# A decoder layer's expert stage: eight lanes of twelve tiles in place of six of sixteen, and residual buffers in the home of the scattered rows

### What does this kernel compute?

```python
def reference(x, ...):
    # attention, retention and cross-attention precede this and give x
    hm = rms_norm(x, moe_norm_g[l])
    x = x + hierarchical_moe(hm, ...)

def per_row(hr):            # one batch element, 32 experts, top 2 of 8 in one of 4 groups
    ...
    gate = (one_hot(g_sel, 4)[:, :, None] * local_w[:, None, :] * g_w[:, :, None]).reshape(S, 32)
    a = jnp.einsum('sd,edf->sef', hr, w_gate)      # d = 1024, f = 256
    u = jnp.einsum('sd,edf->sef', hr, w_up)
    act = jax.nn.silu(a) * u * gate[:, :, None]
    return jnp.einsum('sef,efd->sd', act, w_down)
```

### What was edited?

The 96 tile slots are cut into eight lanes of twelve; weight buffers and first loads become eight, and the rows and weights of a tile are issued when the tile eight back is due, not six back. The ten buffers of scattered rows in `phase3` become halves of five pairs; four of the pairs, seen as float32, are the residual buffers of the last stage, which had buffers of their own before.

```diff
--- before.py
+++ after.py
@@ -16,7 +16,7 @@
 EPS = 1e-6
 NCST = 649
 SEQ_MAX = 4096
-LANES, LANE_TILES = 6, 16
+LANES, LANE_TILES = 8, 12
 FAR = 1048576.0
 
 
@@ -1327,7 +1327,8 @@
         shift = sb("shift", [128, 32], F32, p36)
         b_rt = sb("b_rt", [128, 36], F32, p36)
         NH, NX5 = 10, 8
-        hm_b = [sb("hm_b%d" % i, [128, 1024], BF16, p36) for i in range(NH)]
+        hmx = [sb("hmx%d" % i, [128, 2, 1024], BF16, p36) for i in range(NH // 2)]
+        hm_b = [hmx[i // 2][:, i % 2, :] for i in range(NH)]
         xrow = [sb("xrow%d" % i, [128, 1024], BF16, p36) for i in range(NX5)]
         xz, iot, d_hm = keep.new("rows_zero"), keep.new("iota"), keep.soft("hm_out", NH)
 
@@ -1793,7 +1794,7 @@
                             dve.wait_ge(*rs2_(t + 1))
                             if t >= NH:
                                 dve.wait_ge(*d_hm[t % NH](32 * (t // NH)))
-                            dve.scalar_tensor_tensor(out=hm_b[t % NH][:], in0=x1t[t % NX][:], scalar=sm3[t % NS][:, 21:22], in1=mg[:], op0=ALU.mult,
+                            dve.scalar_tensor_tensor(out=hm_b[t % NH], in0=x1t[t % NX][:], scalar=sm3[t % NS][:, 21:22], in1=mg[:], op0=ALU.mult,
                                                      op1=ALU.mult).then_inc(*hmb.up())
                         if alive(r - 2):
                             x2_add(r - 2, 0)
@@ -1876,7 +1877,7 @@
                             pool.wait_ge(*hmb(t + 1))
                             for k in range(2):
                                 pool.indirect_dma_start(out=xs_d[:, :], out_offset=bass.IndirectOffsetOnAxis(ap=posx[:, k, t:t + 1], axis=0),
-                                                        in_=hm_b[t % NH][:].bitcast(I32), in_offset=None, bounds_check=reg_xs, oob_is_err=False).then_inc(*d_hm[t % NH].up(16))
+                                                        in_=hm_b[t % NH].bitcast(I32), in_offset=None, bounds_check=reg_xs, oob_is_err=False).then_inc(*d_hm[t % NH].up(16))
 
                 p3_sp()
                 p3_act()
@@ -1956,7 +1957,7 @@
                             sp.wait_ge(*B.empty(("y1", n)))
                             sp.dma_start(out=ys_d[i * 128:(i + 1) * 128, :], in_=yt[n % 5][:]).then_inc(*d_y[n % 5].up(16))
                     for t in range(4):
-                        sp.dma_start(out=xo[t][:], in_=out_d[rows(t), :]).then_inc(*d_xo[t].up(16))
+                        sp.dma_start(out=xo[t], in_=out_d[rows(t), :]).then_inc(*d_xo[t].up(16))
                     for s in d_y:
                         sp.wait_ge(*s.all())
 
@@ -2122,23 +2123,23 @@
                     for t in range(4, NT):
                         b = t % 4
                         sp.wait_ge(*d_out[b](16 * (t // 4)))
-                        sp.dma_start(out=xo[b][:], in_=out_d[rows(t), :]).then_inc(*d_xo[b].up(16))
+                        sp.dma_start(out=xo[b], in_=out_d[rows(t), :]).then_inc(*d_xo[b].up(16))
 
                 def p6_dve():
                     for t in range(NT):
                         b = t % 4
                         dve.wait_ge(*d_xo[b](16 * (t // 4 + 1)))
                         dve.wait_ge(*d_y1[b](16 * (t // 4 + 1)))
-                        dve.scalar_tensor_tensor(out=xo[b][:], in0=y1[b][:], scalar=w12[:, 0, t:t + 1], in1=xo[b][:], op0=ALU.mult, op1=ALU.add).then_inc(*sm.up())
+                        dve.scalar_tensor_tensor(out=xo[b], in0=y1[b][:], scalar=w12[:, 0, t:t + 1], in1=xo[b], op0=ALU.mult, op1=ALU.add).then_inc(*sm.up())
                         dve.wait_ge(*sm(2 * t + 1))
                         dve.wait_ge(*d_y2[b](16 * (t // 4 + 1)))
-                        dve.scalar_tensor_tensor(out=xo[b][:], in0=y2[b][:], scalar=w12[:, 1, t:t + 1], in1=xo[b][:], op0=ALU.mult, op1=ALU.add).then_inc(*sm.up())
+                        dve.scalar_tensor_tensor(out=xo[b], in0=y2[b][:], scalar=w12[:, 1, t:t + 1], in1=xo[b], op0=ALU.mult, op1=ALU.add).then_inc(*sm.up())
 
                 def p6_act():
                     for t in range(NT):
                         b = t % 4
                         act.wait_ge(*sm(2 * t + 2))
-                        act.dma_start(out=out_d[rows(t), :], in_=xo[b][:]).then_inc(*d_out[b].up(16))
+                        act.dma_start(out=out_d[rows(t), :], in_=xo[b]).then_inc(*d_out[b].up(16))
                     for s in d_out:
                         act.wait_ge(*s.all())
 
@@ -2150,7 +2151,7 @@
 
         phase3()
         cws.close()
-        xo += [sb("xo_%d" % i, [128, 1024], F32, p36) for i in range(4)]
+        xo += [hmx[i][:].rearrange("p a n -> p (a n)").bitcast(F32) for i in range(4)]
         phase5()
         phase6()
         p36.close()
```

### What did one profiled run look like?

One profiled execution on the slowest core, in us unless ns is written; L12 is line 12 of the kernel. 1 busy time (PEld: TensorE's weight loads), 2 busy tenths in 40 slices (PEclk: granted clock), 3 DMA queues, 4 the chain that ended last, 5 costly groups with the idle time before them and its releaser, 6 DMA issues.

```text
span 2320.0 us, 45158 instructions; the slowest of 8 cores (2272.6 to 2320.0 us)
## 1 busy us (share of the span) xinstructions
PE 1706.7 (74%) x12113; PEld 993.5 (43%) x12113; DVE 1080.7 (47%) x3065; ACT 1147.3 (49%) x2899; POOL 863.8 (37%) x937
## 2 busy tenths in 40 slices
PE   0378888888589999999869999999277878771000
PEld 0144444444255555656436666665134444340000
DVE  3568778777633221111235677776324222223343
ACT  1257777777445677778435555554144444441000
POOL 3357777676300000000012344453535344443332
PEclk9689999999799999999978899999689889996555
DMA  9776666665597444332334467664697788888999
GB/s 207 226 143 128 127 128 127 128 127 91 148 240 188 122 116 105 92 87 60 74 121 111 121 161 169 160 163 120 205 311 246 262 266 277 282 283 270 323 322 316
DMA packets 138001, 415.04 MB, mean 179 GB/s; under 512 B 26776, under 2 KB 51992, under 8 KB 132256
## 3 DMA queue, kind: packets, MB, share of 16 engines
q0 software_dynamic: 57152, 188.30, 37.1%
q1 hardware_dynamic: 71392, 190.29, 25.3%
q10 hardware_dynamic: 9216, 33.56, 3.7%
HBM read 447.16 MB, written 185.60 MB: 273 GB/s over the span
## 4 chain that ended last, share of the span: by engine, by line
PE 51%; DMA 22%; ACT 9%; issue 7%; DVE 5%; POOL 2%; SPq 1%; another core or an unknown queue 1%; POOLq 1%; ACTq 1%; DVEq 0%; PEldq 0%
DMA s_xrow<-xs_s,s_xidx 9%; PE bank L632 7%; DMA s_y<-ys_s,s_pos 6%; PE bank L1204 5%; PE bank L1575 5%; PE bank L1229 5%; PE bank L1190 4%; PE bank L1191 4%; PE bank L1539 4%; PE bank L1984 3%; PE bank L1591 3%; DMA tab_s<-s_tb_m 2%; PE bank L1999 2%; ACT s_junkK L786 1%; ACT s_junkQ L778 1%
## 5 line engine op out<-in xcount | busy, mean ns | idle before, releaser
L1241 ACT ACTIVATE s_PTt<-bank,s_rsk 128x512 bf16<-128x512 f32 (+1 forms) x576 | 354.0, 651 | 159.2 <-DVE s_x2t L1290 80.5
L632 PE MATMUL bank<-s_w_all,s_xT 128*128 128x512 bf16 (+1 forms) x1280 | 292.3, 376 | 2.1 <-DVE s_xT L838 1.4
L1204 PE MATMUL bank<-s_Vaug,s_PTt 128*128 128x129 bf16 x2112 | 220.4, 221 | 27.0 <-ACT s_PTt L1241 26.4
L1204 PEld LDWEIGHTS bank<-s_Vaug,s_PTt 128*128 128x128 bf16 x2112 | 162.3, 98 | 147.4 <-issue 43.2
L1190 PE MATMUL bank<-s_QT,s_KTn 128*128 128x512 bf16 (+1 forms) x576 | 209.3, 363 | 15.0 <-DVE s_KTr L1064 15.0
L1984 PE MATMUL bank<-s_wall,s_XsT 128*128 128x512 bf16 x768 | 207.8, 419 | 11.5 <-ACT s_XsT L2010 11.4
L2080 DVE TENSOR_TENSOR s_hid<-bank,s_sa 128x256 bf16<-128x256 f32 x96 | 40.8, 424 | 314.9 <-ACT s_sa L2015 284.6
L1923 POOL DMA_INDIRECT s_wall<-ewb_all,s_widx x96 | 96.6, 1006 | 219.8 <-PE bank L1999 182.9
L632 PEld LDWEIGHTS bank<-s_w_all,s_xT 128*128 128x128 bf16 x1280 | 120.7, 98 | 132.7 <-issue 7.2
L2010 ACT COPY s_XsT<-bank 128x1024 bf16<-128x1024 bf16 x96 | 97.4, 1015 | 157.6 <-PE bank L1976 101.7
L1229 PE MATMUL bank<-s_w_out,s_aoT 128*128 128x512 bf16 x512 | 125.2, 389 | 10.6 <-DVE s_aoT L1284 6.5
(11 more groups left out here) (337 smaller groups left out, 3857.2 us busy)
## 6 DMA issues: line engine op xcount, KB each, us to landing
ys_s<-s_yt SPq DMA_DIRECT2D x96, 512.0 KB
s_xt<-x SPq DMA_DIRECT2D x32, 512.0 KB
ewb_all<-ew_g POOLq DMA_DIRECT2D x32, 512.0 KB
ewb_all<-ew_u POOLq DMA_DIRECT2D x32, 512.0 KB
ewb_all<-ew_d POOLq DMA_DIRECT2D x32, 512.0 KB
s_x2t<-x SPq DMA_DIRECT2D x32, 512.0 KB, 4.8
x_s<-s_x2t ACTq DMA_DIRECT2D x32, 512.0 KB
s_x3t<-x_s SPq DMA_DIRECT2D x32, 512.0 KB
```

Of the source, the lines that this page charges most:

```text
L632: mm = pe.matmul(B[key][:, 0:n], lhsT=xT[b][:, c, :], rhs=w_all[:, c, a:a + n], start=(c == 0), stop=(c == 7))
L1204: mm = pe.matmul(B[key][:, 0:129], lhsT=pt[:, (s - r0) * 128:(s - r0 + 1) * 128], rhs=Vaug[:, j, h, :], start=(j == 0), stop=(j == 4 * i + s))
L1241: act.activation(out=PTt[m % 4][:, 0:n], in_=B[key][:, 0:n], func=AF.Exp, scale=rsk[:, j, h:h + 1]).then_inc(*B.empties(key))
```

### What were the times without the change?

| | before |
|---|---|
| median of three runs | 2303.78 us |
| time of the profiled execution | 2321.95 us |
| its span, slowest core (5) | 2320.0 us |
| spans of the 8 cores | 2272.6 to 2320.0 us |
| busy, PE / DVE / ACT / POOL | 74% / 47% / 49% / 37% |
| chain: rows for the experts (s_xrow) | 9% |
| chain: result rows in the last stage (s_y) | 6% |

### What happened to the run time?

New time over old: 0.987, so faster.

| | before | after |
|---|---|---|
| median of the runs compared | 2304.8 us (4 runs) | 2275.6 us (3 runs) |
| ratio, 95% interval | | 0.987 [0.983, 0.991] |
| span of the profiled execution, slowest core | 2320.0 us (core 5) | 2273.7 us (core 1) |
| spans of the 8 cores | 2272.6 to 2320.0 us | 2225.2 to 2273.7 us |

What follows compares the result with a forecast made beforehand. The prediction took TensorE's waits for late-issued rows in the expert stage as the bound, with transfers the next limit. Waits -42, loads +12 and last stage 0 summed to -30 us, giving 2274 us, range 2252 to 2302 us.

Steps and rivals of the forecast that it cites:

- The bound: Expert stage: TensorE idles 67.0 us between 1700 and 2104 us for rows issued only three tiles of its work ahead.
- The waits, -42 us: Expert stage: issuing rows five instead of three tiles of TensorE work ahead cuts its waits, 42 us less.
- a bound of 57 us: Expert stage: with 3 MB more at 323 GB/s, 404 us of transfers take about 347, so at most 57 us can go.
- "about half": Expert stage: longer queues let only about half of the at most 57 us through.
- all 67 us: Expert stage: TensorE's idle time for rows between 1700 and 2104 us, most of which the longer lead could remove.
- lead of about 18 us: Expert stage: time from a row load's issue to its use, grown from 11 us, above nearly all landings.
- The extra loads, +12 us: Expert stage: two more lane starts load 3.1 MB of weights, and eight loads instead of six stand at the start; up to 12 us.
- The shared home and the last stage, 0: Last stage: shared residual buffers are loaded at the expert stage's end as before, and the last stage stays; 0 us.
- The other side, 2316 us: Expert stage: transfers already bind at 270 GB/s, the deeper lead only moves the wait, extra loads cost 12 us; 2316 us.

### Why the prediction came out right, and where a term was off

The measured outcome is 1.3% less time (2275.6 against 2304.8 us, ratio 0.987 [0.983, 0.991]), and its main cause is the longer lead of the row and weight loads in the expert stage: with eight lanes kept and every load put back to six tiles ahead the kernel took 1.0023 times [0.9984, 1.0061] the time before, and the stage 434.6 us against 398.7 us in the changed kernel and 428.9 us before. The prediction named this cause and 30 us, and the total came out so. The sizes of its terms did not.

- **The bound.** It said that TensorE waits for rows that are issued only about three tiles of its work ahead. The trace agrees (a tile is 3.6 us of work, 343.3 us for 96 tiles, and the rows that TensorE waits for land after 11 to 14 us in the median of each core's chain of waits), and so does the run with every lead back at six. It spoke of the rows' lead alone, though. With rows eight and weights six tiles ahead (six lanes) the stage took 414.6 us, 14.3 us under before and nearly half of the gain, and TensorE then stood 62.6 to 80.7 us before the matmuls that need the weights. With weights eight and rows six ahead it took 439.3 us, no gain. Rows and weights are issued on one queue, and the whole gain came only with the longer lead for both.
- **The waits, -42 us.** This term was too large. It and the 12 us for loads say that TensorE's idle time falls by 30 us; it fell by 17.2 us, from 85.6 to 68.4. From eight lanes with leads of six to the changed kernel, which differ in the lead alone, it fell by 24.0 us (92.4 to 68.4), with 11.9 us of TensorE's busy time beside it. No row spoke for the size: it rests on a bound of 57 us and on "about half" of it. Half of the 57 us, in which the new loads are already counted, is 28.5 us, and 42 is what has to stand for the waits if 12 for the loads is then set beside it. The bound was too wide as well, since it took one window's 270 GB/s for 404 us. The whole stage before moved 280 GB/s for 428.9 us; with 3.3 MB more that is 123.4 MB, which at the last stage's 323 GB/s takes 382 us and leaves 47 us to win. The reason it gave for not counting on all 67 us, that the transfers become the limit, is what happened: the DMA share went from 0.83 to 0.93, and the row loads that TensorE waited for took 19.6 to 27.7 us from issue to landing (medians on the eight cores) where they had taken 11.2 to 14.4, longer than the lead of about 18 us that was meant to cover them. There were 3 to 7 such waits on a core between 1720 and 2030 us in place of 10 to 13. With half of each result stored (25.2 MB less) the stage took 346.6 us and the idle time fell to 30.0 us, with leads and load order untouched.
- **A term that was missing, -13 us.** TensorE's own busy time fell from 343.3 to 330.3 us for the same instructions, since the granted clock in the stage rose from 0.90 to 0.93 (1 is the upper level, 2.4 GHz; 0.5 is what an idle TensorE shows in the last stage, 1.2 GHz). The prediction held a tile at some 3.7 us of work whatever the gaps between tiles. The waits that go take some of the work's length with them. The Trainium skill, in "TensorE: Matmul & The Clock Gate", section "What's actually happening", says that the array is throttled by default and that activity releases it. The stages here agree: with idle 22, 20, 17 and 9% of the stage the clock was 0.90, 0.90, 0.93 and 0.97.
- **The extra loads, +12 us.** It counted two more lane starts, 3.1 MB. The cores moved 3.3 MB more in the mean, none on one core and 7.9 MB, five loads, on another, depending on how many lane starts fall inside an expert. At the 3.1 us for 1 MB that further loads cost in the changed kernel this is an estimated 10 us; without the longer leads the new lanes made the stage 5.7 us longer (434.6 against 428.9 us). The first 50 us of the stage have 4.4 us more of idle time than before. The prediction spoke of eight loads in place of six at the start, but with eight lanes and only six of them issued at the start it was already 3.5 us more, so most of it comes with the lanes.
- **The shared home and the last stage, 0.** With the shared home alone the ratio was 0.9994 [0.9965, 1.0023]. Between 2150 and 2200 us, in the last stage, the eight cores move 323 to 332 GB/s before and 325 to 334 after, at a share of 0.98 to 1.00.
- **The other side, 2316 us.** This way, in which the lead only moves the wait and the loads cost 12 us, would have needed transfers that bind at 270 GB/s already. They went on to 310 GB/s in the mean of the stage.

So the cause was right, and that the number fits so closely is luck: the waits were set too large and the shorter work was missing, and the two nearly cancel. The 30.2 us are 17.2 of idle time and 13.0 of work; by cause they are 35.9 us for the longer leads less 5.7 for the new lanes, where the prediction had 42 less 12.

One thing stays open. The longer leads help and the transfers limit how much; how much of the remaining 68.4 us is the burst of loads at the stage's start, and how much is spread over it, was only read from the trace (16.3 us in the first 50), not tried. Leads of more than eight tiles were not tried either.

### What carries over to other kernels?

When several transfers share a queue, a longer lead for one of them can be worth much less than for all: here 14.3 us for the rows alone (six lanes), nothing for the weights alone and 35.9 us for both (eight lanes). Look at which wait comes up next once the first is gone. Before counting on hidden waits, divide the stage's bytes by the rate that another stage of the same kernel reaches; here that gives an estimated 382 us as the least for the stage, which took 398.7. After the change each added MB cost 3.1 us, and 25.2 MB less took 52.1 us off the stage, so fewer bytes are the next gain that the runs show. Where TensorE's gaps shrink, expect its work to shrink too, and read the granted clock of the stage beside its busy time.

### What did the runs show of the hardware?

- The same 2112 matmuls of the expert stage took 343.3 us at a mean granted clock of 0.90, 330.3 us at 0.93 and 316.6 us at 0.97, and the clock followed the share of idle time. In a stretch of 50 us with no gap it was 1.00.
- With all eight cores at work, each MB added to a stage at a DMA share of 0.93 cost a core 3.1 us, which is a rate of 325 GB/s, and the last stage ran at 323 to 334 GB/s between 2150 and 2200 us. The Trainium skill, in "HBM Reference", section "Specifications (TRN2)", gives about 358 GB/s for each core when both of a pair stream. The sustained rates here lie some 7 to 10% under it, and a stretch of 50 us at the start of the changed kernel's expert stage showed 309 to 383 GB/s, depending on the core, at a share of 0.98 to 1.01.
- The same load can take twice as long from issue to landing when more is in flight: 128 rows of 2 KB took 8 to 18 us with leads of six tiles (core 5 of the kernel before) and 19 to 27 us with leads of eight (core 1 of the changed kernel), in the pieces of the chain of waits after the first loads.
